# Values' products in two groups a unit, squares on Pool, two copies a unit on ScalarE

**Profiler page.** The page is one execution under the profiler, slowest core; times in us unless marked ns, Lnnn a source line. Parts: engine busy times, 40 slices in busy tenths (PEclk is TensorE's granted clock), DMA queues, the critical chain, the costliest instruction groups (busy, mean ns, idle before and its releaser), DMA issues. The chain is left out here.

```text
span 1569.2 us, 21322 instructions
## 1 busy us (share of the span) xinstructions
PE 1321.3 (84%) x6616; PEld 942.8 (60%) x6616; DVE 960.4 (61%) x1354; ACT 745.6 (48%) x1225; POOL 358.0 (23%) x322
## 2 busy tenths in 40 slices
PE   7798798889999999878888789952799999999930
PEld 1575476756666665434444477752588888888830
DVE  0828875255555555788888545546563457789827
ACT  0435562156555666777767411111442346678612
POOL 0320402032000000335446523221011211212104
PEclk9899899979999999999998789975799999999975
DMA  8410201150000000123310042213654679899925
GB/s 343 133 55 34 72 27 59 36 198 8 8 8 9 1 16 1 28 96 123 108 60 2 6 177 94 94 53 127 278 160 120 207 242 325 327 344 397 336 35 206
DMA packets 68693, 194.33 MB, mean 124 GB/s; under 512 B 26352, under 2 KB 29424, under 8 KB 56464
## 3 DMA queue, kind: packets, MB, share of 16 engines
q1 hardware_dynamic: 62112, 169.77, 28.7%
q0 software_dynamic: 6512, 23.66, 6.4%
HBM read 163.05 MB, written 30.36 MB: 123 GB/s over the span
## 5 line engine op out<-in xcount | busy, mean ns | idle before, releaser
L977 DVE TENSOR_REDUCE NB<-ps 128x1 f32<-128x1280 f32 x128 | 190.6, 1489 | 72.6 <-PE ps L1095 50.4
L1114 PE MATMUL ps<-ident,EX 128*128 128x128 f32 x960 | 155.4, 286 | 22.9 <-DVE KB L966 4.4
L1114 PEld LDWEIGHTS ps<-ident,EX 128*128 128x128 f32 x960 | 111.1, 145 | 72.1 <-issue 48.1
L1551 DVE TENSOR_TENSOR wlo<-wraw,whi 128x1024 fp32r<-128x1024 f32 x112 | 133.4, 1225 | 22.5 <-ACT whi L1651 16.5
L1785 PE MATMUL ps<-whi,xTh 128*128 128x512 f32 x352 | 140.5, 399 | 4.8 <-DVE xTl L1715 4.8
L1785 PE MATMUL ps<-whi,xTl 128*128 128x512 f32 x352 | 138.5, 393 | 0.0
L1651 ACT ACTIVATE whi<-wraw 128x1024 fp32r<-128x1024 f32 x112 | 117.9, 1060 | 43.2 <-PE ps L1785 30.3
L1785 PE MATMUL ps<-wlo,xTh 128*128 128x512 f32 x352 | 138.3, 393 | 0.0
L879 ACT ACTIVATE EX<-ps,NB 128x1024 f32<-128x1024 f32 x96 | 107.0, 1114 | 1.1
L1125 PE MATMUL ps<-wt,V 128*64 128x256 f32 x640 | 104.9, 406 | 0.0
L481 PE MATMUL ps<-whi,xhi 128*128 128x512 f32 (+1 forms) x224 | 91.6, 409 | 12.7 <-POOL wlo L244 12.6
(11 more groups left out here) (280 smaller groups left out, 2884.8 us busy)
## 6 DMA issues: line engine op xcount, KB each, us to landing
wraw<-in_wexp SPq DMA_DIRECT2D x84, 1024.0 KB, 9.5
wraw<-in_w_in SPq DMA_DIRECT2D x32, 256.0 KB, 3.8
row_h<-in_ada_w SPq DMA_DIRECT2D x4, 2048.0 KB, 8.3
row_l<-in_ada_w SPq DMA_DIRECT2D x4, 2048.0 KB, 8.1
adar<-in_ada_w SPq DMA_DIRECT2D x2, 3072.0 KB, 18.3
xraw<-in_xT SPq DMA_DIRECT2D x4, 1280.0 KB, 20.9
row_l<-in_w_out SPq DMA_DIRECT2D x2, 2048.0 KB, 12.6
xt<-in_x SPq DMA_DIRECT2D x8, 512.0 KB, 3.5
```

The costliest lines, as they stand in the source:

```text
L977: dve.tensor_reduce(NB[:, t % 4:t % 4 + 1], flat[:, T:2 * T] if t % 2 else flat[:, 0:T], AX.X, ALU.max, negate=True).then_inc(a2["mx_d"], 1)
L1114: mm = pe.transpose(ps[:, bank(slot), b * 256 + a * P:b * 256 + (a + 1) * P], EX[:, (2 * n + a) % 4, kt * P:(kt + 1) * P], ident[:, :])
L1551: eng.tensor_tensor(wlo4[:, u, :], wraw4[:, u, :], whi4[:, u, :].bitcast(F32), ALU.subtract).then_inc(a4[name], 1)
```

**Old kernel.**

| | before |
|---|---|
| median of 3 runs | 1575.05 us (1571.99 to 1575.64) |
| profiled execution, its own time | 1571.0 us |
| its span | 1569.2 us |
| TensorE matmul busy | 1321.3 us (84%) |
| VectorE busy | 960.4 us (61%) |
| ScalarE busy | 745.6 us (48%) |
| Pool busy | 358.0 us (23%) |
| weights turned (L1114), on TensorE | 155.4 us |
| values' products (L1125), on TensorE | 104.9 us |
| maxima (L977), on VectorE | 190.6 us |
| copies of weights (L1012 VectorE, L895 ScalarE) | 87.7 and 66.5 us |

**Reference program.**

```python
# 8 grouped-query heads of width 64, keys and values of 2 heads, 1280 keys (256 context + 1024)
s = jnp.einsum('bkgqd,bksd->bkgqs', qblk, k).astype(jnp.float32) * scale
p = jax.nn.softmax(s, axis=-1).astype(v.dtype)
return jnp.einsum('bkgqs,bksd->bkgqd', p, v)
...
# 4 differential heads: two maps of width 32, values of width 64
s = jnp.einsum('bhmqd,bhmsd->bhmqs', qblk, k).astype(jnp.float32) * scale
p = jax.nn.softmax(s, axis=-1)
w = (p[:, :, 0] - lam * p[:, :, 1]).astype(v.dtype)
return jnp.einsum('bhqs,bhsd->bhqd', w, v)
...
yc_l = merge_heads(rms_norm(oc_l, diff_subln_g) * (1.0 - lam_init))
```

**Change tried.** TensorE multiplies values in two groups a unit: steps 3 and 4 of the unit before in step 1, and steps 0, 1 and 2 of the unit itself in step 4. For that wt has five places in place of three. In differential heads ScalarE copies steps 1 and 3 and VectorE steps 0, 2 and 4; before, ScalarE copied step 3 alone. The squares of a unit's outputs move from VectorE to Pool, ahead of the gain, into two buffers; VectorE sums them one unit later, in step 2.

```diff
@@ -532,7 +532,7 @@
         KB = sb("KB", [P, 4, T], F32R, p2)
         subg = sb("subg", [P, DV], F32, p2)
         rst = sb("rst", [P, 2, ST * DH], F32, p2)
-        sq = sb("sq", [P, 2, DV], F32, p2)
+        sq = sb("sq", [P, 2, 2, DV], F32, p2)
         st = sb("st", [P, 4, 4, P], F32, p2)
         raw = sb("raw", [P, TT, GD], F32, p2)
         NB = sb("NB", [P, 4], F32, p2)
@@ -546,7 +546,7 @@
         sel = sb("sel", [P, 32], F32, p2)
         rpart = sb("rpart", [P, 512], F32, p2)
         EX = sb("EX", [P, 4, T], F32, p2)
-        wt = sb("wt", [P, 3, 512], F32, p2)
+        wt = sb("wt", [P, 5, 512], F32, p2)
         E1a = sb("E1a", [P, T], F32, p2)
         E1b = sb("E1b", [P, T], F32, p2)
         p2.close()
@@ -554,7 +554,7 @@
 
         a2 = {n: sem(n) for n in (
             "rowv_out", "adab_in", "row_in0", "row_in1", "wo_in0", "wo_in1", "wo_hi", "wo_lo", "bc_rdy", "lam_e",
-            "raw_in", "k0_in", "rep_d", "pt_full", "hi_d", "dve_free", "act_free", "sq_d", "sg_d", "s_mm", "mx_d", "es_d", "e_d", "c_d", "sc_d", "add_d",
+            "raw_in", "k0_in", "rep_d", "pt_full", "hi_d", "dve_free", "act_free", "sq_d", "ssq_d", "sg_d", "s_mm", "mx_d", "es_d", "e_d", "c_d", "sc_d", "add_d",
             "pv_mm", "ot_d", "subg_in", "sub_st", "sn_d")}
         NROW = 8
         HEADS = GH + DH
@@ -651,7 +651,7 @@
                     count += 1
         SLOTS = count
 
-        BY_ACT = ((0, 2, 4), (3,))
+        BY_ACT = ((0, 2, 4), (1, 3))
         copied_by_act = {slot_step[NSTEP * n + j] for n in range(UNITS) for j in range(NSTEP) if j in BY_ACT[n >= DU]}
         dve_count = [sum(x not in copied_by_act for x in range(slot + 1)) for slot in range(SLOTS)]
 
@@ -802,8 +802,12 @@
 
             def gain(n):
 
+                pool.wait_ge(a2["dve_free"], free_count(slot_back[n]))
+                if n - DU >= 2:
+                    pool.wait_ge(a2["ssq_d"], n - DU - 1)
+                y = unit_out(n)
+                pool.tensor_tensor(sq[:, n % 2, :, :], y, y, ALU.mult).then_inc(a2["sq_d"], 1)
                 pool.wait_ge(a2["sq_d"], n - DU + 1)
-                y = unit_out(n)
                 pool.tensor_tensor(y, y, subg[:, :].unsqueeze(1).broadcast_to([P, 2, DV]), ALU.mult).then_inc(a2["sg_d"], 1)
 
             def add_maps(n, a):
@@ -890,9 +894,9 @@
                 if not by_act(slot_step[u]):
                     return
                 act.wait_ge(a2["pt_full"], slot_step[u] + 1)
-                if u >= 3:
-                    act.wait_ge(a2["pv_mm"], u - 2)
-                act.activation(wt[:, u % 3, :], ps[:, bank(slot_step[u]), :], ACT.Copy).then_inc(a2["act_free"], 1)
+                if u >= 5:
+                    act.wait_ge(a2["pv_mm"], u - 4)
+                act.activation(wt[:, u % 5, :], ps[:, bank(slot_step[u]), :], ACT.Copy).then_inc(a2["act_free"], 1)
 
             def take(n):
 
@@ -995,11 +999,12 @@
                 dve.wait_ge(a2["pt_full"], slot + 1)
                 dve.tensor_tensor(ysm[:, 2 * (n % 4):2 * (n % 4) + 2, col:col + GD], ps[:, bank(slot), 0:2 * GD].rearrange("p (a d) -> p a d", a=2),
                                   RC[:, q:q + 2, 0:1].broadcast_to([P, 2, GD]), ALU.mult).then_inc(a2["dve_free"], 1)
-                if n >= DU:
-                    dve.wait_ge(a2["dve_free"], free_count(slot))
-                    y, at = unit_out(n), (n // 4 - GH) * ST + 2 * (n % 4)
-                    ch.link(dve.tensor_tensor(sq[:, :, :], y, y, ALU.mult))
-                    dve.tensor_reduce(rst[:, 0, at:at + 2], sq[:, :, :], AX.X, ALU.add).then_inc(a2["sq_d"], 1)
+
+            def squares(n):
+
+                at = (n // 4 - GH) * ST + 2 * (n % 4)
+                dve.wait_ge(a2["sq_d"], n - DU + 1)
+                dve.tensor_reduce(rst[:, 0, at:at + 2], sq[:, n % 2, :, :], AX.X, ALU.add).then_inc(a2["ssq_d"], 1)
 
             def step_by_dve(n, j):
 
@@ -1007,9 +1012,9 @@
                 if by_act(slot_step[u]):
                     return
                 dve.wait_ge(a2["pt_full"], slot_step[u] + 1)
-                if u >= 3:
-                    dve.wait_ge(a2["pv_mm"], u - 2)
-                dve.tensor_copy(wt[:, u % 3, :], ps[:, bank(slot_step[u]), :]).then_inc(a2["dve_free"], 1)
+                if u >= 5:
+                    dve.wait_ge(a2["pv_mm"], u - 4)
+                dve.tensor_copy(wt[:, u % 5, :], ps[:, bank(slot_step[u]), :]).then_inc(a2["dve_free"], 1)
 
             for r in range(first_turn[0]):
                 turn_lo(r)
@@ -1019,6 +1024,8 @@
                 for j in range(NSTEP):
                     if j == 3 and n:
                         output(n - 1)
+                    if j == 2 and n >= DU + 2:
+                        squares(n - 2)
                     for t in ended_at(n, j):
                         maximum(t)
                     if j in (1, 3) and n + 1 >= DU and n + 1 < UNITS:
@@ -1032,7 +1039,9 @@
                     step_by_dve(n, j)
             output(UNITS - 1)
 
-            dve.wait_ge(a2["sq_d"], UNITS - DU)
+            for n in (UNITS - 2, UNITS - 1):
+                squares(n)
+            dve.wait_ge(a2["ssq_d"], UNITS - DU)
             scale = (1.0 - LAM_INIT) ** -2
             dve.tensor_scalar(rst[:, 0, :], rst[:, 0, :], scale / DV, scale * EPS, ALU.mult, ALU.add).then_inc(a2["sub_st"], 1)
             dve.wait_ge(a2["sub_st"], 2)
@@ -1122,7 +1131,7 @@
                     pe.wait_ge(a2["ot_d"], n)
                 pe.wait_ge(free_sem(slot_step[u]), free_count(slot_step[u]))
                 for b in range(2):
-                    mm = pe.matmul(ps[64 * b:64 * b + 64, 7, 0:256], v[:, 2 * j + b, :], wt[:, u % 3, b * 256:(b + 1) * 256],
+                    mm = pe.matmul(ps[64 * b:64 * b + 64, 7, 0:256], v[:, 2 * j + b, :], wt[:, u % 5, b * 256:(b + 1) * 256],
                                    start=(j == 0), stop=(j == NSTEP - 1))
                 mm.then_inc(a2["pv_mm"], 1)
 
@@ -1152,9 +1161,12 @@
                     for r in row_sums_at(n, j):
                         row_sum(r)
                     turn_weights(n, j)
-                    u = NSTEP * n + j - 2
-                    if u >= 0:
-                        values(u)
+                    if j == 1 and n:
+                        values(NSTEP * n - 2)
+                        values(NSTEP * n - 1)
+                    if j == 4:
+                        for i in range(3):
+                            values(NSTEP * n + i)
             for u in (NSTEP * UNITS - 2, NSTEP * UNITS - 1):
                 values(u)
             turn_back(UNITS - 1)
```

**After the run.** Faster: a run takes 0.74% less time than it did.

The changed kernel takes 1562.79 us (median of 4 runs, 1559.1 to 1564.88) against 1574.8 us before (4 runs); the ratio is 0.9926 with a 95% interval of 0.9906 to 0.9946. It is faster by 12 us, where 36 were forecast.

A forecast was written before the change was run, and what follows sets the result against it. TensorE was taken to set the pace in grouped-query heads and VectorE to be nearest the limit in differential heads. The terms were 1575 - 21 - 16 = 1538 us; the forecast said 1539 us, range 1522 to 1558 us.

The forecast's parts named there:

- Grouped-query heads, TensorE sets the pace, -21 us: Grouped-query heads: TensorE sets the pace; three fewer groups of 64-row products save 0.65 us in each of 32 units, 21 us.
- leaving a group: TensorE in grouped-query heads: going out of a group of 64-row products was claimed to cost about 0.11 us.
- entering: TensorE in grouped-query heads: going into a group of 64-row products, estimated at about the same cost as leaving, 0.11 us.
- Differential heads, -16 us: Differential heads: VectorE loses 1.75 us of work a unit, of which 1.0 us comes back in each of 16 units.
- VectorE is nearest to the limit: Differential heads: VectorE, busy 43.3 of 50 us against TensorE's 41.8, was claimed to be closest to the limit.
- the chain of scores, maximum, exponential and scores again: Differential heads: chain and TensorE follow close behind VectorE, so 1.0 us of 1.75 us a unit comes back.
- Copies on ScalarE and squares on Pool have room: Differential heads: ScalarE gains a copy and Pool a small product; busy 34.4 and 23.0 of 50 us, both have room.
- The way to slower that the prediction named: Attention: bank waits, ScalarE's copies behind exponentials and VectorE awaiting Pool's squares would give 1593 us; chance of slower 0.05.
- turns in a row that wait for their two banks: Part of the slower case: successive turns on TensorE wait for two banks; the case put 0.3 us on each of 32 units.
- After attention nothing changes: The work following attention: claimed to stay the same, with no change in time.

The follow-up runs named there:

- E1a: Not a run: a buffer that Pool's TENSOR_TENSOR (L818) reads in the profile lines of the changed kernel; it has no measured time or ratio.

**Why the prediction was right or wrong.**

The direction was right and the size was not: 36 us were forecast, 12 came. The main cause is the order in which TensorE does the values' products in the differential units. With the old order put back there alone, and all the rest of the change kept, the kernel took 1549.55 us, 22.9 us less than the kernel before on the same chip (ratio 0.9853, 0.9826 to 0.9881); the change itself was 11.4 us less than before when timed again (1561.82 against 1573.26 us, ratio 0.9933, 0.9912 to 0.9955). The grouping in 16 units thus costs about 11 us.

With the grouped-query part of the change alone the kernel took 17.9 us less. So the differential units took back some 6 to 8 us of the kernel's time (12.0 in place of 17.9 us, 1562.79 and 1561.82 us in place of 1554.57), where 16 us more were forecast. In the profiles they took back 12.0 and 14.2 us, by units 31 to 47. The two measures differ because stretches in which nothing was changed differ from profile to profile too: in eight profiles attention starts at 305.9 to 309.4 us, and what follows it takes 673.6 to 677.0 us. (The terms of the forecast give 1538 us; it said 1539.)

A unit is one head and 256 queries; units 0 to 31 are grouped-query heads and units 32 to 47 differential ones.

**Grouped-query heads, TensorE sets the pace, -21 us: held, in part by luck.** The prediction took 0.65 us off each of 32 units, for three groups of 64-row products fewer. With only this part of the change the kernel took 1554.57 us beside 1572.46, 17.9 us less. The profiles show 18.3 to 19.9 us over units 1 to 30. But no unit became 0.65 us shorter: of units 1 to 29, 19 became 1.08 us shorter (9.21 to 8.12), and of the ten in which queries or keys are turned as well nine became 0.1 to 0.46 us longer. One error was set off against the other. In units without turns the term was too small: leaving a group costs 0.16 us and not 0.11, as twelve products in a row showed (0.43 us for four, 0.11 us each and not 0.12), which makes 0.78 us with the 0.10 us for entering, and TensorE's wait of 0.2 us for the exponential went too. In units with turns the gain was lost, and TensorE's waits for the bank behind the turns of queries grew from 4.1 to 8.4 us between 350 and 550 us. The Trainium skill, TensorEngine Tiling (Array Packing), section Key Properties, says that a change of tiling mode drains TensorE; the trace agrees, as products on 64 columns between instructions on 128 cost about 0.16 us going out, and only once for twelve in a row.

**Differential heads, -16 us: wrong, and in sign.** The failing step was "VectorE is nearest to the limit", with 43.3 of 50 us busy, and so 1.0 us a unit from the 1.75 us of work that it loses and the 0.66 us that TensorE loses. Units 31 to 47 became 12.5 us longer. VectorE's busy share was no limit: with differential units left wholly as before it was busy 149.3 us in the eleven units 32 to 42, with copies and squares moved off it and the products in their old order 136.3 us, and both stretches took 178.3 us. (These 13.0 us are 1.2 us a unit and not 1.75; part of the square's time had been a wait, as shown below.) What bound the differential units was the chain of scores, maximum, exponential and scores again, which runs through TensorE, VectorE and ScalarE in turn. The prediction named that chain, as a thing that would limit the gain, but put what the grouping adds to it at nothing. The grouping puts eight products more between the last turn of weights and the next scores (1.16 us became 2.03 us in unit 35), and four more ahead of ScalarE's taking of the result, behind which the next exponential stands (1.26 became 1.69 us). VectorE's idle time ahead of its maxima went from 9.4 to 23.5 us between 660 and 800 us. Units with full clock became 0.61 us (unit 34, 14.89 to 15.50) and 0.83 us longer (unit 42, 13.29 to 14.12), the same to within 0.02 us in a second profile.

Each half of the grouping has its own cost. Splitting only the three products again brought the first distance back to 1.14 us, what it is in the same unit before the change, and units 31 to 47 from 266.3 and 268.5 to 261.4 us; in the kernel's time this can't be told from the change (1558.3 us, ratio 0.9924, 0.9895 to 0.9954). Splitting only the pair brought the second distance from 1.67 to 1.33 us, what it is in the same unit with the old order, and the units to 259.5 us, and the kernel to 1554.76 us (ratio 0.9871, 0.9847 to 0.9895). The old order, with both split, gave 255.2 us. From 266.3 us these are 4.9, 6.8 and 11.1 us: the halves add up, within the 2.2 us by which the two profiles of the change differ. It is seen most cleanly in the two units that had full clock in all these runs: the three cost 0.32 and 0.33 us in unit 34, 0.55 and 0.57 us in unit 42, with the pair grouped and not, and the pair costs 0.20 to 0.22 us in both. So about half of the added delay (0.87 and 0.43 us) reaches the length of a unit. The last head is different: in units 43 to 46, which turn no later queries and keys, the three grouped save 2.4 to 2.8 us, and only the pair costs (2.2 to 2.6 us). Why was not tested, and with the pair split the granted clock was 0.90 there, in the other three cases 0.82 to 0.84.

**Copies on ScalarE and squares on Pool have room: true, and worth little.** With ScalarE's second copy taken away and the grouping kept, the kernel took 1560.52 us, as the change. With the old order, moving copies and squares was worth 5 us in the medians (1554.57 to 1549.55), whose intervals overlap, and the profiles place nothing of it in the differential units (units 31 to 47 took 254.3 and 255.2 us). The way to slower that the prediction named had these copies and squares as its cause in the differential heads; neither showed a cost. Its other half, turns in a row that wait for their two banks, did not come in grouped-query units without turns of queries (eight turns in a row took 0.96 us, four 0.43 us); where queries are turned, the waits for a bank did grow.

**What the clock did.** In units 32 to 42 the mean granted clock was 0.98 before and 0.92 and 0.91 in two profiles of the change, that is, about 7 and 30 to 34 us at 1.2 in place of 2.4 GHz (twice the missing share of the length). But the clock doesn't rank the runs: with the old order it was 0.93, nearly that of the change, and the stretch was 10.7 us shorter; with the pair split it was 0.88, the lowest of all, and the stretch was 3.5 us shorter than with the change. Units with full clock show the loss without it. How much of the 12.5 us the slower clock added in the long units (36: 19.53 us at 0.91 before, 21.07 at 0.89) is not separated. The Trainium skill, TensorE: Matmul & The Clock Gate, section What's actually happening, has the clock drop to 1.2 GHz after idling; the trace agrees in a fall of the changed kernel. TensorE had been idle since 699.02 us, when the wait in the line below began, and from 700.40 to 707.20 us the granted clock was 0.50, after 1.00 from 697.00 to 700.38 us:

```profile
701.27 1.09 PE L1144 MATMUL ps<-J,OT 128*128 128x64 f32 x4 [2.25 <-DVE KB L970]
```

The busy time of a whole stretch does not tell the clock, though: with the old order TensorE was busy 153.1 of 178.3 us, a larger share than before the change (148.5 of 176.6 us), at 0.93 in place of 0.98.

**After attention nothing changes: held**, 673.9 and 673.8 us (673.6 to 677.0 us in eight profiles, over work that is the same).

**What to carry to other kernels.**

Grouping work of one kind on an engine saved time for each switch here only where that engine set the pace: the same grouping was worth -1.08 us a unit in grouped-query units without turns, where TensorE was busy 9.00 of 9.22 us, and +0.6 to +0.8 us in differential units, where a chain through three engines set the pace. Before moving work that nobody awaits within a list, see what stands behind it in the list, and keep it behind the instruction on which the chain hangs. A busy share of 87%, highest of all engines, did not show that VectorE was the limit here; the test is to take work off the busiest and see whether the stretch gets shorter. And a forecast that comes out near the measured sum should be checked by kind of unit, as two errors can cancel.

**What the runs showed of the hardware.**

VectorE's square of 128 x 128 elements took 1.06 us in the mean where the same size took Pool 0.40 us, and it was waiting. In the kernel before one began at 707.05 and ended at 708.41 us, as Pool's addition (705.21, 3.06 us) ended at 708.27. With the squares gone from VectorE, the small product of two statistics takes the wait over: one began at 688.11 and took 1.02 us, to 689.13, when Pool's addition (686.07, 3.04 us) ended at 689.11, and its mean went from 319 to 500 ns. These are the lines of the changed kernel:

```profile
686.07 3.04 POOL L818 TENSOR_TENSOR EX<-EX,E1a 128x256 f32<-128x256 f32 x2 [5.66 <-ACT E1a L889]
...
688.11 1.02 DVE L989 SCALAR_TENSOR_TENSOR CC<-SS,lam,RC 128x1 f32<-128x1 f32 x1
```

The Trainium skill, SBUF — State Buffer, section Who interferes with whom, has a VectorE instruction with two SBUF inputs block fully while a GpSimd instruction that reads SBUF holds the port pair they share; the trace agrees to 0.02 us in the end times of this pair, and the nine of these products that took over 1 us all ended 0.01 to 0.03 us after an instruction of Pool with two inputs.
